# Output projection by token halves in a hybrid decoder layer: half one's norm and operand splits placed under half two, squares summed on GpSimd

**Profile.** The page is one execution under the profiler, slowest core; times in us unless marked ns, Lnnn a source line. Parts: engine busy times, 40 slices in busy tenths (PEclk is TensorE's granted clock), DMA queues, the critical chain, the costliest instruction groups (busy, mean ns, idle before and its releaser), DMA issues.

```text
span 1757.9 us, 31596 instructions
## 1 busy us (share of the span) xinstructions
PE 1703.9 (97%) x11702; PEld 1639.4 (93%) x11702; DVE 1032.9 (59%) x1936; ACT 648.8 (37%) x1261; POOL 163.4 (9%) x182
## 2 busy tenths in 40 slices
PE   8999999999999999999999978999999999999996
PEld 3799999999999999999999967999999999999996
DVE  3733433445445544523235379888888867767788
ACT  5443332233322333222223235666666622222223
POOL 0000000000000000000000020000000024444452
PEclk9999999999999999999999988999999999999999
DMA  9446454223322331021123421666656876666642
GB/s 318 124 130 193 144 157 120 75 68 90 90 60 67 90 97 53 24 84 48 48 72 89 123 72 40 254 231 234 233 224 247 319 244 244 243 233 241 249 173 111
DMA packets 209637, 261.72 MB, mean 149 GB/s; under 512 B 18699, under 2 KB 162999, under 8 KB 209574
## 3 DMA queue, kind: packets, MB, share of 16 engines
q1 hardware_dynamic: 202854, 252.22, 43.2%
q10 hardware_dynamic: 6720, 8.67, 1.4%
HBM read 181.95 MB, written 78.90 MB: 148 GB/s over the span
## 4 chain that ended last, share of the span: by engine, by line
PE 88%; DVE 7%; DMA 2%; issue 1%; ACT 1%; SPq 0%; DVEq 0%; ACTq 0%
PE PS L1274 45%; PE PS L1491 33%; PE PS L1202 3%; PE PS L1327 1%; PE PS L1218 1%; DMA araw<-in_w_ada 1%; DVE RG L1562 1%; DVE XX L1562 1%; PE PS L1402 1%; PE PS L1408 1%; PE PS L1394 1%; PE PS L1396 1%; DVE WHL L2030 1%; DMA RG<-xm_d 1%; PE PS L1266 0%
## 5 line engine op out<-in xcount | busy, mean ns | idle before, releaser
L1491 PE MATMUL PS<-XX,WHL 128*128 128x264 f32 x5376 | 671.9, 287 | 23.6 <-DVE XX L1562 9.9
L1491 PEld LDWEIGHTS PS<-XX,WHL 128*128 128x128 f32 x5376 | 666.3, 191 | 29.5 <-DVE XX L1562 11.2
L1274 PE MATMUL PS<-XH,whi 128*128 128x352 f32 x1728 | 562.6, 326 | 1.8 <-issue 1.8
L1274 PE MATMUL PS<-XH,wlo 128*128 128x352 f32 x1728 | 555.9, 322 | 0.0
L1274 PE MATMUL PS<-XL,whi 128*128 128x352 f32 x1728 | 555.3, 321 | 0.0
L1274 PEld LDWEIGHTS PS<-XH,whi 128*128 128x128 f32 x1728 | 324.9, 188 | 7.2 <-issue 5.3
L1274 PEld LDWEIGHTS PS<-XL,whi 128*128 128x128 f32 x1728 | 325.5, 188 | 0.9
L1274 PEld LDWEIGHTS PS<-XH,wlo 128*128 128x128 f32 x1728 | 325.2, 188 | 0.0
L694 POOL TENSOR_TENSOR WS_<-WR 128x256 f32<-128x256 f32 (+1 forms) x32 | 24.6, 768 | 1365.9 <-DMA WR<-in_w_up 1010.6
L1567 DVE TENSOR_TENSOR wlo<-raw,whi 128x1024 fp32r<-128x1024 f32 x72 | 88.0, 1222 | 107.3 <-ACT whi L800 106.4
L800 ACT ACTIVATE whi<-raw 128x1024 fp32r<-128x1024 f32 x72 | 75.9, 1054 | 124.9 <-PE PS L1274 121.0
(11 more groups left out here) (331 smaller groups left out, 1728.9 us busy)
## 6 DMA issues: line engine op xcount, KB each, us to landing
xd_d<-RG SPq DMA_DIRECT2D x105, 528.0 KB, 2.7
XX<-xd_d SPq DMA_DIRECT2D x105, 528.0 KB, 6.3
raw<-in_w_in SPq DMA_DIRECT2D x64, 512.0 KB, 5.0
araw<-in_w_ada SPq DMA_DIRECT2D x48, 512.0 KB, 5.5
WR<-in_w_up SPq DMA_DIRECT2D x16, 1024.0 KB, 6.1
WR<-in_w_down SPq DMA_DIRECT2D x32, 512.0 KB, 3.4
zp_d<-zr ACTq DMA_DIRECT2D x16, 512.0 KB, 2.7
Z<-zp_d SPq DMA_DIRECT2D x8, 1024.0 KB, 5.8
```

What stands on the lines that cost most here:

```text
L1274: ins = pe.matmul(PB[:, bank, 0:BLK], w[:, w0:w0 + P], x[:, k, a0:a1], start=(k == 0 and j == 0), stop=(k == n_k - 1 and j == 2))
L1491: ins = pe.matmul(acc(ACC[i])[:, u, :], w[wx], x[xx], start=(i < 4 and k == 0 and j == 0), stop=(k == n_k - 1 and j == 2), skip_group_chec ...
```

**Starting point.**

- time, median of 3: 1758.17 us (1757.87 to 1759.43)
- span of the profiled execution: 1757.9 us
- PE busy: 1703.9 us (97%)
- DVE busy: 1032.9 us (59%)
- ACT busy: 648.8 us (37%)
- POOL busy: 163.4 us (9%)

**Task.**

```python
    merged = jax.nn.sigmoid(ga) * y_a + jax.nn.sigmoid(gb) * y_b
    return merged @ w_out, new_conv, C1, n1, m1
...
    x = x + gt1 * mix
    h = _rmsnorm(x, g2n) * (1 + sc2) + sh2
    x = x + gt2 * (jnp.square(jax.nn.relu(h @ w_up)) @ w_down)
...
def _rmsnorm(x, g):
    xf = x.astype(jnp.float32)
    y = xf * lax.rsqrt(jnp.mean(xf * xf, axis=-1, keepdims=True) + EPS)
    return (y * g.astype(jnp.float32)).astype(x.dtype)
```

**Change tried.** The projection runs through its eight output tiles for the first 528 tokens, then through the eight for the other 528 (sixteen half tiles of two blocks of 264 tokens, accumulators double-buffered; w_out is loaded and split twice). XH and XL are kept by halves. Squares are added up by GpSimd. Under the products of half two come, for half one, the norm sum, square root and reciprocal, the norm products `hb0`, and the splits of operands 0 and 4; the MLP weight splits are spread there too. After the last half tile the norm of half two is finished, and operands 2, 1, 3, 5, 6 are made. `t1` and `t4` and two of the norm products of half two are GpSimd's; before, GpSimd had three norm products of half one.

```diff
-XSEQ = [(0, k) for k in range(4)] + [(4, k) for k in range(4)] + [(i, k) for k in range(4) for i in (2, 1)] + \
-       [(i, k) for i in (3, 5, 6) for k in range(4)]
+XSEQ = [(i, k) for i in (0, 4, 2, 1, 3, 5, 6) for k in range(4)]
...
-    xT = sb("xT", [P, T], scope=norm)
-    SQ = sb("SQ", [P, T], scope=norm)
+    xT = sb("xT", [P, 2, HALF], scope=norm)
+    SQ = sb("SQ", [P, 2, HALF], scope=norm)
     SQA = sb("SQA", [P, T], scope=norm)
+    xs = sb("xs", [P, 2, 5, P], scope=norm)
+    RSTD = sb("RSTD", [P, T], scope=norm)
...
+    def out_acc(m, u):
+        return PS[:, 2 * (m % 2) + u, 0:SUB]
...
+    RMS = PS[:, 6:8, 0:SUB]
+    XTR = PS[:, 4:6, :]
...
+        def phase4(h, i):
+            for x in range(2):
+                m = 2 * i + x if h == 0 else KT + 2 * i + x
+                wraps = isinstance(i, int) and i == KT // 2 - 1
+                if not (h == 1 and wraps):
+                    n2 = x if wraps else 2 + 2 * i + x
+                    tile(T4_ + m + 2, x, w_out[:, :, bass.ds(n2 * P, P)])
+                    sp.wait_ge(s["xtr_done"], m + 1)
+                    load_xs(1 if wraps else h, n2, x)
+                store_xm(h, 2 * i + x, m, s["xm_out7"] if h == 1 and wraps and x == 1 else s["xm_out"])
+        phase4(0, 0)
+        sp.wait_ge(s["st_out"], 16 * 5)
         load_up(0)
-        store_xm(KT - 2, s["xm_out"])
-        store_xm(KT - 1, s["xm_out7"])
+        with sp.Fori(1, KT // 2 - 1) as i:
+            phase4(0, i)
+        phase4(0, KT // 2 - 1)
+        for i in range(KT // 2):
+            phase4(1, i)
...
+        for m in range(2 * KT - 1):
+            h = m // KT
+            if m == 6:
+                up_sums(0)
+            if m == 11:
+                up_last_sum(0)
+            sqa = SQA[:, HALF * h:HALF * h + HALF]
+            pool.wait_ge(s["sq_done"], m + 1)
+            if m > 0:
+                pool.wait_ge(s["sqa_done"], m)
+            if m % KT == 0:
+                pool.tensor_copy(sqa, SQ[:, m % 2, :]).then_inc(s["sqa_done"], 1)
+            else:
+                pool.tensor_tensor(sqa, sqa, SQ[:, m % 2, :], ALU.add).then_inc(s["sqa_done"], 1)
         pool.wait_ge(s["rstd_done"], 2)
-        pool.wait_ge(s["scl"], KT - 1)
-        for k in (4, 5, 6):
-            pool.tensor_tensor(half(k, 0), half(k, 0), RSTD[:, 0:HALF], ALU.mult).then_inc(s["hbp"], 1)
+        for k in (5, 6):
+            pool.wait_ge(s["scl"], k + 1)
+            pool.tensor_tensor(A[:, k, HALF:TP], A[:, k, HALF:TP], RSTD[:, HALF:TP], ALU.mult).then_inc(s["hbp"], 1)
+        for k in range(4):
+            pool.wait_ge(s["t2b"], k + 1)
+            if k == 0:
+                pool.wait_ge(s["smp"], 1)
+            pool.tensor_tensor(half(k, 0), half(k + 4, 1), T2B[:, k, :], ALU.subtract).then_inc(s["t1p"], 1)
+        for k in range(4):
+            pool.wait_ge(s["xl2"], x_count(4, k))
+            pool.tensor_tensor(half(k + 4, 0), half(k + 4, 0), T2B[:, k, :], ALU.subtract).then_inc(s["t4p"], 1)
...
+        def residual_rows(h, x, m):
+            act.wait_ge(s["xtr_done"], m + 1)
+            if not (isinstance(m, int) and m < 2):
+                act.wait_ge(O_FREE[1], P4_ + m - 1)
+            act.activation(xT[:, x, 0:4 * P if h == 0 else LPH], XTR[:, 0, 0:4 * P if h == 0 else LPH], ACT.Copy)
+            act.activation(xT[:, x, 4 * P if h == 0 else LPH:HALF], XTR[:, 1, 0:16 if h == 0 else NS], ACT.Copy) \
+               .then_inc(s["xtr_copy"], 1)
+        def square(h, n, x, m):
+            act.wait_ge(O_FREE[1], P4_ + m + 1)
+            if not (isinstance(m, int) and m < 2):
+                act.wait_ge(s["sqa_done"], m - 1)
+            act.activation(SQ[:, x, :], A[:, bass.ds(n, 1), HALF * h:HALF * h + HALF].rearrange("p o n -> p (o n)"), ACT.Square) \
+               .then_inc(s["sq_done"], 1)
...
+                m = 2 * i + x
+                residual_rows(0, x, m)
+                square(0, m, x, m)
+                hi(T4_ + m + 2, x)
...
+        for n in range(KT):
+            m, x = KT + n, n % 2
+            residual_rows(1, x, m)
+            if n < KT - 1:
+                square(1, n, x, m)
+                if n < KT - 2:
+                    hi(T4_ + m + 2, x)
+            up_hi(0, n) if n < 7 else None
+            if n == 1:
+                rms(0)
+            if n == 3:
+                xhi(0, 0)
+                xhi(0, 1)
+            if n == 4:
+                xhi(0, 2)
+                xhi(0, 3)
+            if n == 5:
+                xhi(4, 0)
+                xhi(4, 1)
+            if n == 6:
+                xhi(4, 2)
+                xhi(4, 3)
+        act.wait_ge(s["sqa_done"], 2 * KT - 2)
+        for u in range(2):
+            act.wait_ge(O_FREE[u], P4_ + 2 * KT)
+            act.activation(SQ[:, 1, SUB * u:SUB * u + SUB], A[:, KT - 1, HALF + SUB * u:HALF + SUB * u + SUB], ACT.Square) \
+               .then_inc(s["sq_done"], 1)
         rms(1)
...
+        act.wait_ge(s["lo_done"], T4_ + 2 * KT)
         s1_copy(0, UB[:])
-        xhi(4, 3)
         for i, k in XSEQ[8:]:
             xhi(i, k)
...
+        def residual_turn(h, i, x, m):
+            pe.wait_ge(res_in[x], 32 * i + 32 if h == 0 else 176 + 48 * i)
+            if isinstance(m, int) and m == 0:
+                pe.wait_ge(s["fin1_copy"], 2)
+            else:
+                pe.wait_ge(s["xtr_copy"], m)
+            for b in range(4):
+                w = P if h == 0 or b < 3 else LPH - 3 * P
+                turn(XTR[:, 0, P * b:P * b + w], xs[0:w, x, b, :])
+            w = 16 if h == 0 else NS
+            turn(XTR[:, 1, 0:w], xs[0:w, x, 4, :]).then_inc(s["xtr_done"], 1)
+        def out_part(h, m, x, k, u):
+            for j, (w, xx) in enumerate(((whi, XH2), (whi, XL2), (wlo, XH2))):
+                ins = pe.matmul(out_acc(x, u), w[:, x, P * k:P * k + P], xx[:, h, k, SUB * u:SUB * u + SUB],
+                                start=(k == 0 and j == 0), stop=(k == KT - 1 and j == 2))
+            return ins
+        def out_first():
+            for b in range(3):
+                pe.wait_ge(acc_free[b], P4_)
+            pe.wait_ge(s["lo_done"], T4_ + 1)
+            for k in range(KT):
+                pe.wait_ge(s["merged_lo"], k + 1)
+                for u in range(2):
+                    ins = out_part(0, 0, 0, k, u)
+                    if k == KT - 1:
+                        ins.then_inc(O_DONE[u], 1)
+        def out_product(h, m, x, before=None):
+            pe.wait_ge(s["lo_done"], T4_ + m + 1)
+            for u in range(2):
+                if not (isinstance(m, int) and m < 2):
+                    pe.wait_ge(O_FREE[u], P4_ + m - 1)
+                for k in range(KT):
+                    if before is not None:
+                        before(u, k)
+                    ins = out_part(h, m, x, k, u)
+                ins.then_inc(O_DONE[u], 1)
+        def rms_sum(src, h, start, stop):
+            for u in range(2):
+                ins = pe.matmul(RMS[:, u, :], ones[:], src(u), start=start, stop=stop)
+            if stop:
+                ins.then_inc(s["rms_mm"], 1)
+        def squares_sum(h):
+            return lambda u: SQA[:, HALF * h + SUB * u:HALF * h + SUB * u + SUB]
+        def early_sum(u, k):
+            if (u, k) == (1, 4):
+                pe.wait_ge(s["sqa_done"], 2 * KT - 1)
+                pe.wait_ge(s["rms_sqrt"], 1)
+                rms_sum(squares_sum(1), 1, True, False)
...
+        for n in range(KT):
+            residual_turn(1, n // 2, n % 2, KT + n)
+            if n == 1:
+                pe.wait_ge(s["sqa_done"], KT)
+                rms_sum(squares_sum(0), 0, True, True)
+            out_product(1, KT + n, n % 2, early_sum if n == KT - 1 else None)
...
+        def last_squares(u):
+            return SQ[:, 1, SUB * u:SUB * u + SUB]
+        for u in range(2):
+            pe.wait_ge(O_FREE[u], P4_ + 2 * KT - 1)
         for i in FIRST:
             if i == 2:
-                pe.wait_ge(s["rms_sqrt"], 3)
+                pe.wait_ge(s["xtr_copy"], 2 * KT)
+            if i == 1:
+                for u in range(2):
+                    pe.wait_ge(O_FREE[u], P4_ + 2 * KT)
+            if i == 3:
+                pe.wait_ge(s["rms_sqrt"], 2)
             turn_of(0, i)
             for k in range(4):
+                if (i, k) == (0, 3):
+                    pe.wait_ge(s["sq_done"], 2 * KT + 1)
+                    rms_sum(last_squares, 1, False, True)
...
             dve.wait_ge(s["split_hi"], k + 1)
-            dve.tensor_tensor(XL[:, k, :], A[:, k, :], XH[:, k, :].bitcast(F32), ALU.subtract).then_inc(s["merged_lo"], 1)
...
+        def residual(h, n, x, m, u):
+            a0 = HALF * h + SUB * u
             an = A[:, bass.ds(n, 1), :].rearrange("p o n -> p (o n)")
             gt = MOD[:, bass.ds(16 + n, 1), :].rearrange("p o c -> p (o c)")
-            dve.wait_ge(acc_done[b], P4_ + n + 1)
-            if b < 2:
```

(289 more changed lines are left out.)

7 lines of the change are left out of this document (1 added, 6 removed).

**After the run.** The edit cost 0.57% of the run time.

The changed kernel takes 1770.33 us (median of 4, 1767.78 to 1771.56) against 1758.8 us for the kernel before on the same chip: a ratio of 1.0057, 95% interval 1.0045 to 1.007, so about 10 us slower.

A forecast was written before the change was run, and what follows sets the result against it. TensorE was taken as the limit during the projection, VectorE from its last tile to the first full-speed MLP product. Half tiles repaid, tail -2 us and half two +6 us summed to +4 us: 1762 us, range 1751 to 1772.

The forecast's parts named there:

- Half two, +6 us: Projection, second 528 tokens: VectorE's 8.1 us step against TensorE's 6.5; excess 7.3 us, about 1 us absorbed, so +6 us.
- the strongest rival: Double buffering hides half two's long steps, GpSimd mostly runs while VectorE waits; tail 8 us shorter, 1750 us; faster given 0.29.
- GpSimd, +6 us for ten operations: Tail: ten GpSimd operations slow VectorE's beside them, put at +6 us, after a 0.76 us split took 1.85 us.
- The tail, -2 us net: Last tile's end to first full-speed MLP product: VectorE loses 15.4 us of work, gains +1.2, +2.9, +3.0 and +6; net -2 us.
- the reciprocal: Tail: the reciprocal over 528 columns takes 3.5 us in place of 2.35 us, +1.2 us.
- VectorE's wait in front of it: Tail: VectorE idles while the squares, their sum and the square root pass, +2.9 us.
- four waits of 0.8 us for ScalarE's splits: Tail: four ScalarE splits are exposed, +3.0 us.
- Half tiles cost nothing in the end: Projection: half tiles of 6.5 us against 12.7/2 before, an extra 2 us over the stage, repaid.
- the vanished waits for the norm sums in the last tile: Projection's last tile: waits for the norm sums go, repaying the extra 2 us and the held first product.
- a first product held by VectorE's splits: Start of the projection: the first product is held to VectorE's splits, a cost said to be repaid; no separate size given.

**Why the change cost time, and what the prediction had right.**

The change was forecast to be slower, 1762 us in a range of 1751 to 1772; it took 1770.33 us against 1758.8 us. Direction and range held, the range with 2 us to spare; the size, +4 us forecast, was 10 us (ratio 1.0057). Two terms were too small: GpSimd's by 4.4 us, and the half tiles', put at nothing, by about 3 us.

The main cause is VectorE, in two places. In half two (the products of the second 528 tokens) the reciprocal, norm products and operand splits of half one make its step 8.1 us long under a TensorE half tile of 6.64 us, and TensorE waits: with only VectorE's order changed, so that part of that work fills its 1.66 us wait for ScalarE's weight copy, the kernel took 1763.27 us, 6.0 us better by ratio. In the tail, from the last projection product to the first full-speed pass of the MLP, the ten operations given to GpSimd hold up VectorE's own: with them back on VectorE it took 1765.68 us, 4.4 us better. With both it took 1761.53 us, a ratio of 1.0007 (0.9996 to 1.0018) to the kernel before: the two explain the slowdown. What is left then balances: the half tiles cost about 3.3 us and half two is 1.0 us longer than without the early work, and the tail of 46.4 us is 3.5 us shorter than the 49.9 us before.

Point by point:

- *Half two, +6 us* (VectorE's step of 8.1 us against TensorE's 6.5, about 9 us with the reciprocal). Right in mechanism and size: the trace has 8.1 us, and 8.9 us with the reciprocal. Half two, from the residual after its second product to the end of the projection, takes 46.4 us against 40.7 us with the early work taken out of it, 5.7 us. Double buffering absorbed only part of the long steps; the strongest rival would have had it hide them.
- *GpSimd, +6 us for ten operations.* Mis-sized. Compared with the run that has none of them, the VectorE operations beside them are 10.4 us longer: 1.0 in two norm products, 1.0 in a small sample operation, 3.9 around the sums and splits of operand 1, 4.5 in the four splits of operand 3. About 6 us of VectorE work were saved for it, so giving the ten operations away was a loss, of 3.7 us in the tail (50.1 against 46.4 us).
- *The tail, -2 us net.* It came out level from the last product on, 50.1 against 49.9 us; counted as the prediction does, from VectorE's last residual, it grew by 1.3 us (50.0 against 48.7). The GpSimd term explains the miss. The others came out near: the reciprocal 3.45 for 2.35 us (+1.1, forecast +1.2), VectorE's wait in front of it 2.5 us (forecast 2.9), four waits of 0.8 us for ScalarE's splits (forecast 3.0 in all). The early work took 14.9 us out of the tail (64.9 us without it), but the tail before had its own hiding: one of three reciprocals and most of the second were done while TensorE still ran the last tile.
- *Half tiles cost nothing in the end.* This step failed. It put 6.5 us for a half tile, 2 us over the stage, and let the vanished waits for the norm sums in the last tile repay this and a first product held by VectorE's splits. Without the 5.7 us delay the projection would have ended at 1042.2 us, not 1038.35 us. Of these 3.9 us, 0.6 us is a later start of the stage in that execution, so about 3.3 us was not repaid (2.1 us up to VectorE's last residual, where the prediction ends the stage). In the two traces a pair of half tiles takes 13.28 us where a tile takes about 12.8, 4 us over the eight; the first half tile, held by the splits, lost about 3.6 us more than the first tile did before; and of the 6 us that the last tile lost before, 2 us are lost again to the norm sums in half two. No run isolates this price.

The corrected sum is 3.3 + 0.2 + 5.7 = 9.2 us, which with the later start is the 9.8 us by which the MLP's full-speed pass starts late.

**To carry to other kernels.**

Work hidden under a matmul stage must fit the slower engine's step and not just its idle share: here VectorE, in order, had 8.1 us of list under 6.64 us of products, and moving independent work ahead of the operation that waits for another engine gave the time back. An operation moved from VectorE to GpSimd is not gone from VectorE when both read SBUF: here ten of them saved it about 6 us and lengthened its other operations by 10.4 us. Compare what such a move saves with what the neighbours lose. Count what a stage already hides before taking credit for hiding it: the old last tile hid one reciprocal and most of another.

**What the hardware showed.**

VectorE and GpSimd slowed each other: in the four splits of operand 3, beside four subtractions on GpSimd, each engine's operation took 1.75 us (7.02/4 and 6.98/4), where the split alone takes 0.64 us and GpSimd's addition of the same 128x528 alone 1.33 us. The Trainium skill says so ("SBUF — State Buffer", section "SBUF: two separate sides"): a VectorE operation with two SBUF inputs and a GpSimd operation that reads SBUF lock the same port pair for a whole instruction, and the later one waits. The trace agrees in kind: 1.75 us is nearer to the two times added, 1.97 us, than to either alone.

An operation with one tensor input was slowed too. The scaling of 496 columns takes 0.47 us in its other steps, but 1.49 us beside a GpSimd sum; the run with GpSimd's tail operations back on VectorE and the one without the early work show it again, 1.49 and 1.50 us (timelines of VectorE, then GpSimd, changed kernel):

```profile
1014.32 1.49 DVE L2108 TENSOR_SCALAR A<-A,S 128x496 f32<-128x496 f32 x1
```

```profile
1013.26 2.26 POOL L722 TENSOR_TENSOR WS_<-WR,WS_ 128x512 f32<-128x512 f32 x1
```

A residual, whose main input is PSUM, kept its 0.49 us beside such a sum in half one (VectorE, then GpSimd):

```profile
978.12 0.49 DVE L1673 SCALAR_TENSOR_TENSOR A<-PS,MOD,xT 128x264 f32 x1 [0.17 <-issue]
```

```profile
976.83 2.28 POOL L716 TENSOR_TENSOR WS_<-WR 128x512 f32<-128x512 f32 x1
```
